# ScalarE's activation tables named by hand in a two-layer transformer block

### What is the reference?

```python
# layer 1
q, k = rmsnorm(q, q_g), rmsnorm(k, k_g)
p = jax.nn.softmax(logits, axis=-1)                 # differential attention, 8 heads, two maps each
out = rmsnorm(out, subln_g) * (1.0 - lambda_init)
gate = jax.nn.gelu(gr)                              # recurrent branch
r = jax.nn.sigmoid(... + b_a); i = jax.nn.sigmoid(... + b_x)
a = jnp.exp(log_a); mult = jnp.sqrt(-jnp.expm1(2.0 * log_a))
merged = jax.nn.sigmoid(g_attn) * y_attn + jax.nn.sigmoid(g_rnn) * y_rnn
# layer 2: 8 heads with compressed, selected and windowed keys, 8 heads with forget gates
p = masked_softmax(l, mask)                         # three per head, then one per head
act = g * jax.nn.sigmoid(SWIGLU_ALPHA * g) * (lin + 1.0)   # 32 experts, 4 per token
```

### Which lines change?

Each `preload_act_table_set` is one table load on ScalarE, at that place of its program. With loads placed by hand the compiler places none. The loops over heads and over expert items hold no load; the set `natural_log_exp_and_others` serves exponential and logarithm.

```diff
@@ norm_to_cols (five calls)
+                act.preload_act_table_set("sqrt_and_others")
                 for t in range(TT):
                     link(act.activation(sq[:, :], x[:, t, width_at:width_at + width], ACT.Square,
...
@@ first-layer attention
+                act.preload_act_table_set("sqrt_and_others")
                 for m in range(2):
...
                 act.activation(rstd[:, :, :, :], stat[:, :, :, :], ACT.Sqrt).then_inc(s["rooted"], 1)
+                act.preload_act_table_set("exp_and_others")
...
@@ second-layer attention
+            act.preload_act_table_set("sigmoid_and_others")
             act.wait_ge(f_loaded, 32)
             act.activation(wfh[:, :, :], wf[:, :, :], ACT.Copy).then_inc(s["wf_high"], 1)
             act.activation(R2[:, 1, :, 2 * P:NG_END], R2[:, 1, :, 2 * P:NG_END], ACT.Sigmoid).then_inc(s["gates_ready"], 1)
+            act.preload_act_table_set("gelu_apprx_tanh_and_others")
...
+            act.preload_act_table_set("natural_log_exp_and_others")
             act.wait_ge(s["out_product"], 4)
...
+            act.preload_act_table_set("sqrt_and_others")
             act.wait_ge(s["mean_taken"], 1)
             act.activation(mix_scale[:, 0:8], mix_scale[:, 0:8], ACT.Sqrt).then_inc(s["rooted"], 1)
...
```

More of the change, by code:

```diff
@@ L2098, in last_stage, with ple_gates @@
         sg = tb("ple_gate", [P, TT, D])
-        gemm.phase(1, block_pieces(ring, A["w_ple_gate_2"][0]), rows_of(hT),
-                   gemm.drain("act", range(4), lambda eng, p, b, j, bk: eng.activation(sg[:, j, b * 512:(b + 1) * 512], bk[:, :],
-                                                                                       ACT.Sigmoid)))
+        def ple_gates(act, p, b):
+            if b == 0:
+                act.preload_act_table_set("sigmoid_and_others")
+            gemm.drain("act", range(4), lambda eng, p, b, j, bk: eng.activation(sg[:, j, b * 512:(b + 1) * 512], bk[:, :],
+                                                                                ACT.Sigmoid))(act, p, b)
+        gemm.phase(1, block_pieces(ring, A["w_ple_gate_2"][0]), rows_of(hT), ple_gates)
         tmp, stat = tb("ple_tmp", [P, 2, D]), tb("final_stat", [P, 3, TT])
@@ L2380, in gates @@
             def gates(act, p, b):
+                if p == 0 and b == 0:
+                    act.preload_act_table_set("sigmoid_and_others")
                 if p < 2:
```

### What does the profiler show before the change?

One profiled execution on the slowest core, in us unless ns is written; L12 is line 12 of the kernel. 1 busy time (PEld: TensorE's weight loads), 2 busy tenths in 40 slices (PEclk: granted clock), 3 DMA queues, 4 the chain that ended last, 5 costly groups with the idle time before them and its releaser, 6 DMA issues. The chain is left out here.

```text
span 3372.0 us, 35944 instructions
## 1 busy us (share of the span) xinstructions
PE 2900.9 (86%) x12191; PEld 2249.7 (67%) x12191; DVE 1968.1 (58%) x2110; ACT 1642.9 (49%) x1755; POOL 194.0 (6%) x261
## 2 busy tenths in 40 slices
PE   6849687797799989878777299999999999999947
PEld 5538454685688877745456278788788788788825
DVE  2442334324342422454333389999999999999953
ACT  3332223312231322254541178777887877877722
POOL 0020000000000000101100200000000000000010
PEclk9979657798899999876777599999999999999969
DMA  4143000122122224001001389999999999999950
GB/s 159 63 181 141 22 0 0 50 100 75 50 100 100 100 75 115 1 1 51 0 1 43 124 334 379 365 374 380 364 373 377 373 369 378 377 365 375 360 189 25
DMA packets 163253, 616.17 MB, mean 183 GB/s; under 512 B 15406, under 2 KB 32512, under 8 KB 127200
## 3 DMA queue, kind: packets, MB, share of 16 engines
q1 hardware_dynamic: 142328, 549.85, 43.1%
q0 software_dynamic: 15664, 46.41, 3.8%
q10 hardware_dynamic: 5184, 18.88, 1.4%
HBM read 573.60 MB, written 41.45 MB: 182 GB/s over the span
## 5 line engine op out<-in xcount | busy, mean ns | idle before, releaser
L1810 PE MATMUL bank<-unit_high,hT_high 128*128 128x512 f32 x1680 | 675.1, 402 | 9.0 <-DVE hT_low L1906 6.7
L1894 DVE TENSOR_TENSOR unit_low<-weight_ring,unit_high 128x2048 fp32r<-128x2048 f32 x280 | 636.5, 2284 | 74.6 <-ACT unit_high L1968 69.2
L1811 PE MATMUL bank<-unit_low,hT_high 128*128 128x512 f32 x1680 | 665.3, 396 | 0.0
L1812 PE MATMUL bank<-unit_high,hT_low 128*128 128x512 f32 x1680 | 665.0, 396 | 0.0
L1968 ACT ACTIVATE unit_high<-weight_ring 128x2048 fp32r<-128x2048 f32 x280 | 536.5, 1917 | 210.5 <-PE bank L1812 189.3
L195 DVE TENSOR_TENSOR split_low<-weight_ring,split_high 128x2048 fp32r<-128x2048 f32 (+1 forms) x92 | 208.1, 2270 | 652.2 <-ACT split_high L192 652.2
L192 ACT ACTIVATE split_high<-weight_ring 128x2048 fp32r<-128x2048 f32 (+1 forms) x92 | 173.6, 1896 | 686.8 <-PE bank L175 631.5
L1810 PEld LDWEIGHTS bank<-unit_high,hT_high 128*128 128x128 f32 x1680 | 317.5, 189 | 93.9 <-issue 19.1
L1812 PEld LDWEIGHTS bank<-unit_high,hT_low 128*128 128x128 f32 x1680 | 317.4, 189 | 75.4
L1811 PEld LDWEIGHTS bank<-unit_low,hT_high 128*128 128x128 f32 x1680 | 317.7, 189 | 70.8
L1894 DVE TENSOR_TENSOR unit_low<-raw_units,unit_high 128x2048 fp32r<-128x2048 f32 x140 | 317.1, 2285 | 14.6 <-ACT unit_high L1968 14.6
(11 more groups left out here) (465 smaller groups left out, 4158.1 us busy)
## 6 DMA issues: line engine op xcount, KB each, us to landing
weight_ring<-in_w_up SPq DMA_DIRECT2D x226, 1024.0 KB, 6.6
weight_ring<-in_w_down SPq DMA_DIRECT2D x86, 1024.0 KB, 8.8
raw_units<-in_w_up SPq DMA_DIRECT2D x70, 1024.0 KB, 8.0
raw_units<-in_w_down SPq DMA_DIRECT2D x70, 1024.0 KB, 6.5
weight_ring<-in_w_in SPq DMA_DIRECT2D x36, 1024.0 KB, 7.5
expert_out<-expert_rows ACTq DMA_DIRECT2D x36, 512.0 KB, 7.9
expert_out<-blank_rows POOLq DMA_DIRECT2D x31, 512.0 KB, 21.3
weight_ring<-in_w_out SPq DMA_DIRECT2D x8, 1024.0 KB, 7.4
```

The costliest lines, as they stand in the source:

```text
L1810: pe.matmul(bk, h[:, k, :], wh, start=first, stop=False)
L1811: pe.matmul(bk, h[:, k, :], wl, start=False, stop=False)
L1812: return pe.matmul(bk, l[:, k, :], wh, start=False, stop=last)
L1894: dve.tensor_tensor(ul[:, u % SPLIT, :], raw[raw_at(i, u)], uh[:, u % SPLIT, :].bitcast(F32), ALU.subtract)\
```

### How long did it take before?

| | |
|---|---|
| median of 3 runs | 3365.16 us (3362.98 to 3385.29) |
| profiled execution | 3373.59 us, span 3372.0 us |
| busy PE / DVE / ACT / POOL | 2900.9 / 1968.1 / 1642.9 / 194.0 us |
| second-layer heads, 1430 to 1730 us | PE 226.58, DVE 135.82, ACT 163.48 us busy of 300; granted clock 0.72 |
| expert stage, 2100 to 3300 us | PE 1145.21, DVE 1078.62, ACT 909.29 us busy of 1200; granted clock 0.97 |
| first-layer attention, 370 to 600 us | PE 188.68, DVE 88.48, ACT 66.42 us busy of 230; granted clock 0.65 |

### What did the forecast say?

The prediction took the second-layer heads to be bound by a chain through ScalarE once per head, with no engine full. It summed 3365 - 37 (loads) + 4 (loads ahead of norms) - 10 (clock) to about 3322 us, range 3298 to 3339.

### What happened to the run time?

Run time went down by 1.4%.

The changed kernel took 3326.26 us (3323.62 to 3329.02), the kernel before in the same comparison 3371.07 us: a ratio of 0.9863, 95% interval 0.9824 to 0.9901, or about 45 us less. The profiled execution took 3326.31 us, with a span of 3324.7 us; 47.3 us shorter than the span before. Two stages explain nearly all of that, in opposite directions: the second-layer heads, and the first-layer attention, whose granted clock differs from execution to execution of one and the same kernel.

The account below looks back on a forecast made before the run.

Parts of the forecast that it names:

- the first-layer attention: First-layer attention: its load, now in front of the squares, loses hiding and costs 1.28 us.
- table loads on the chain of the second-layer heads: Second-layer attention: two loads of 1.28 us around each of 16 logarithms, 41.0 us in all, go; about 37 us gained.
- the clock's part in the heads: Second-layer heads: TensorE's waits shrink, so the granted clock of 0.72 should rise; estimated gain 10 us.
- the waits: Second-layer heads: VectorE's 61.0 us and TensorE's 57.0 us of waits exceed the loads' 41.0 us; about 37 us comes off.
- waits for the maxima: Second-layer heads: TensorE's waits of about 3 us per head shrink to under 1 us in the first eight heads.
- the expert stage: Expert stage: loads of 2.57 us an item go, but TensorE shows no idle time there, so nothing is gained.
- the loads in front of the squares: Norms, sub-norm and first-layer attention: loads at block starts lose some 5 us, 1 to 2 us won at the last root.

### Why the total was near and two of its terms were not

The forecast was 3322 us, 43 us less; measured were 3326.26 us and 45 us less. The sum came close because two errors met, and one of them was luck: the heads gained 21 us more than forecast, and the first-layer attention took 21 us longer in that execution, which a second execution of the same kernel did not repeat. In a second comparison the changed kernel gained 64 us, and two variants of it that kept the heads without loads gained 72 us each beside the kernel before.

**Main cause, as forecast: table loads on the chain of the second-layer heads.** Before, ScalarE loaded a table ahead of each logarithm and another ahead of the exponential behind it, 2.57 us in each of 16 heads, with VectorE and then TensorE waiting at the end. One set for both functions takes the loads out, and the stretch from the first to the last logarithm fell from 287.1 to 219.1 us. With 32 loads of that same set put back and nothing else, it took 288.2 us and the kernel 3390.78 us, ratio 1.0025 (0.9998 to 1.0052) to the kernel before: the gain hangs on these loads alone. With one load of each pair put back it took 254.3 us, in between.

On the choice of the set, the Trainium skill (ScalarE: Activation LUTs, Table sets: the hidden batching unit) names `natural_log_exp_and_others` as holding both functions; the 32 loads that are gone from this trace agree. The same page of the Trainium skill (What ACT_TABLE_LOAD costs) counts about 2.66 us for a switch, 1.28 us of load and 1.38 us of drain. Here the load is 1.283 us as it says, but no drain shows. In the fifth head of the kernel before, the exponential was over at 1540.08 us, the load started at 1540.10 us and the logarithm at 1541.39 us:

```profile
1539.51 0.57 ACT L1231 ACTIVATE cmp_w_then_probs<-bank 31x512 f32<-31x512 f32 x1
1540.10 1.28 ACT L1218 ACT_TABLE_LOAD   x1
1541.39 0.21 ACT L1218 ACTIVATE logarithms<-exp_sums 128x12 f32<-128x12 f32 x1
```

The measurement decides: 1.29 us for a switch.

**Mis-sized: the clock's part in the heads, and the waits.** The forecast took 37 us for the waits and 10 us for the clock, 47 us in all. Measured were 68.0 us from the first to the last logarithm. TensorE's busy time for about the same matmuls fell by 42.2 us, 222.1 to 179.9 us, as the granted clock rose from 0.72 to 0.88. Its waits for the maxima fell by only 23.9 us. The forecast had them at under 1 us in the first eight heads. That held from the fifth to the eighth, where waits of 3.1 to 3.4 us became 0.8 us or less. In the second to fourth head there are two waits each. The first shrank to 0.8 us or less too, but the second grew, from 3.04, 2.65 and 3.18 us to 6.07, 5.68 and 6.22 us: between the two VectorE prepares the forget gates ahead of the next maxima. From the end of the first wait to the end of the second it was 11.6 to 12.2 us before and 10.8 to 11.4 us after, so VectorE set the pace of this piece both times, and a quicker TensorE came to its wait sooner and waited longer. With one load put back in each head the stretch took 254.3 us at 0.78, so each load of 1.28 us cost about 2.2 us in all. In the sixth head a 128x512 matmul took 0.63 us soon after a wait of 3.38 us before, and 0.40 us soon after one of 0.80 us in the changed kernel; after its three long waits the first matmul, 128x384, took 0.69 us, after the wait of 0.80 us 0.45 us. The Trainium skill (TensorE: Matmul & The Clock Gate, HAM oscillation — how this bites in real kernels) tells of matmul bursts that come back at the lower clock after waits; the trace agrees, 0.72 with waits for the maxima of 57.0 us in sum and 0.88 with 33.1 us.

**Missed: the first-layer attention.** The forecast held this stage for unchanged but for 1.28 us. In the changed kernel's first trace it took 231.3 us against 210.0 us, and gave back 21.3 us of the gain. It wasn't the change, as far as the runs reach: the same kernel, run again, took 215.0 us there, and with the stage's loads put back where they stood it took 229.0 us. Kernels with the same instructions up to the second layer took from 205.5 to 233.7 us, at clocks from 0.68 (in 205.5 us) to 0.54 (in 233.7 us). With both loads put back in each head and the rest of the change in place, ten runs had a median 5.5 us above that of thirteen runs of the kernel before, and the interval ends at 17.6 us; so the change does not cost this stage 21 us on average, while a few us are not excluded. So executions differ there, with identical work on every engine, and the sum of one execution carries up to some 28 us of it. Beside the kernel before in the second comparison, the changed kernel took 3312.48 us, ratio 0.9807 (0.9761 to 0.9853). What decides the clock in one execution wasn't found out. The Trainium skill (TensorE: Matmul & The Clock Gate, What's actually happening) states that the window over which the clock gate watches activity runs freely and isn't reset when a kernel starts. That could let one program be granted different clocks, and the two traces of the same kernel, 0.55 and 0.63, fit it, but no run here tests it.

**Held: the expert stage.** The forecast gave nothing for the 70 loads that left the expert stage, 90 us of ScalarE, because TensorE shows no idle time there. The stage lasted 1303.6 us before and 1303.4 us after, and with 68 loads put back 1304.0 us; over all traces it lies between 1303.6 and 1304.0 us with such loads and between 1301.6 and 1303.4 us without, so they cost 2.4 us at most.

**Held in size: the loads in front of the squares.** The forecast counted 4 us lost on balance. A load set at the start of a block isn't hidden, as the timeline of ScalarE in the changed kernel's first-layer attention shows:

```profile
354.87 1.28 ACT L701 ACT_TABLE_LOAD   x1 [3.73 <-PEq L236]
356.17 3.62 ACT L705 ACTIVATE diff_out<-QKV 128x4096 f32<-128x4096 f32 x1
```

The engine was idle until the block began, then loaded, then squared. Read by starts in the two traces, four blocks lost 1.2 to 1.3 us each in this way (this one, the sub-norm, the two norms of the second layer whose root table had stayed loaded); three norms only moved the load from behind the squares to ahead of them, 0 us. The first exponential of the second layer came 0.5 us sooner after the projection ahead of its block: 1.4 us won by the load in front of it that is gone, less 0.9 us, as a load that was hidden in a wait before now stands ahead of the copies of the keys. The last root came 0.4 us sooner: 1.0 us won by its load, less 0.6 us for the load at the front of the last block. That is about 5.1 - 0.9 = 4.2 us lost. Of these places only the first-layer attention was tried by itself: with its loads put back as they stood, its first exponential started 27.6 us after the last copy of the projection, as in the kernel before, and not 28.9 us as in the changed kernel.

### What carries over to other kernels?

Look at the table loads between short activations on a chain: if one set holds both functions, each load taken out can be worth more than its own time, here 2.2 us for 1.28 us, as the granted clock rose with it. Look also for pieces of the chain where another engine sets the pace; in three heads here that was VectorE's other work, and a quicker TensorE only waited longer. Loads on an engine that runs ahead of the bound one brought nothing, and a load that was hidden and moved to the front of a block that starts at a barrier cost its 1.28 us. Before a difference in a stage of many short waits is put down to a change, take a second trace of the same kernel.

### What was not expected of the hardware?

- 1.28 us of load per head on ScalarE moved the granted clock of a TensorE stage in step: 0.88 with none, 0.78 with one, 0.71 with two, and the heads' time with it, 219.1, 254.3 and 288.2 us.
- The stretch of the second-layer heads repeats within 0.2 us between executions (219.1 to 219.3 us in four traces without loads; 287.1 and 287.0 us in the kernel before), while the first-layer attention, with the same work, varies by 28 us.
